# GpSimd multiplies the last pair of output chunks, with an earlier first load and moved norm sums, in a two-layer hybrid decoder step

**Profiler page.** The page is one execution under the profiler, slowest core; times in us unless marked ns, Lnnn a source line. Parts: engine busy times, 40 slices in busy tenths (PEclk is TensorE's granted clock), DMA queues, the critical chain, the costliest instruction groups (busy, mean ns, idle before and its releaser), DMA issues.

```text
span 951.8 us, 18789 instructions
## 1 busy us (share of the span) xinstructions
PE 939.2 (99%) x7942; PEld 893.0 (94%) x7942; DVE 683.3 (72%) x933; ACT 426.2 (45%) x714; POOL 43.4 (5%) x148
## 2 busy tenths in 40 slices
PE   8999999999999999999999999999999999999996
PEld 8899999999989889999999999999999988999996
DVE  6787787866996569674557877787679757786544
ACT  6432453335774145542334225533277643554243
POOL 0000111110010000000000001111101000000000
PEclk9999999999999999999999999999999999999999
DMA  7334222144334463323332442122423451652222
GB/s 278 105 113 145 67 68 67 52 119 148 97 100 164 147 226 129 129 91 113 133 124 71 135 144 59 55 67 61 169 90 117 134 197 60 225 206 69 85 72 100
DMA packets 38421, 112.56 MB, mean 118 GB/s; under 512 B 11104, under 2 KB 14048, under 8 KB 36928
## 3 DMA queue, kind: packets, MB, share of 16 engines
q1 hardware_dynamic: 38080, 110.46, 35.4%
q0 software_dynamic: 256, 0.88, 0.3%
HBM read 93.85 MB, written 17.47 MB: 117 GB/s over the span
## 4 chain that ended last, share of the span: by engine, by line
PE 86%; DVE 7%; ACT 5%; issue 1%; DMA 1%; SPq 0%; DVEq 0%; ACTq 0%
PE acc L564 25%; PE acc L566 24%; PE acc L565 24%; ACT w_hi L955 1%; PE misc L702 1%; ACT decay L1047 1%; DVE w_lo L1242 1%; PE misc L688 1%; PE misc L755 1%; DVE halo L1767 1%; PE misc L777 1%; PE acc L847 1%; PE misc L796 1%; PE misc L827 1%; ACT decay L1054 1%
## 5 line engine op out<-in xcount | busy, mean ns | idle before, releaser
L564 PE MATMUL acc<-hin,w_hi 128*128 128x288 f32 x1504 | 450.9, 300 | 0.3 <-DVE x L1688 0.3
L566 PE MATMUL acc<-hin,w_lo 128*128 128x288 f32 x1504 | 442.9, 295 | 0.0
L565 PE MATMUL acc<-hin,w_hi 128*128 128x288 f32 x1504 | 442.9, 294 | 0.0
L564 PEld LDWEIGHTS acc<-hin,w_hi 128*128 128x128 f32 x1504 | 282.1, 188 | 13.0 <-issue 11.3
L955 ACT ACTIVATE w_hi<-w_raw 128x1024 fp32r<-128x1024 f32 x119 | 125.7, 1057 | 367.8 <-PE acc L566 367.2
L565 PEld LDWEIGHTS acc<-hin,w_hi 128*128 128x128 f32 x1504 | 282.3, 188 | 0.4
L566 PEld LDWEIGHTS acc<-hin,w_lo 128*128 128x128 f32 x1504 | 282.1, 188 | 0.0
L1242 DVE TENSOR_TENSOR w_lo<-w_raw,w_hi 128x1024 fp32r<-128x1024 f32 x119 | 145.5, 1222 | 122.0 <-ACT w_hi L955 121.7
L564 PE MATMUL acc<-mix,w_hi 128*128 128x288 f32 x416 | 123.5, 297 | 1.1 <-DVE mix L1248 0.7
L566 PE MATMUL acc<-mix,w_lo 128*128 128x288 f32 x416 | 122.6, 295 | 0.0
L565 PE MATMUL acc<-mix,w_hi 128*128 128x288 f32 x416 | 122.5, 295 | 0.0
(11 more groups left out here) (223 smaller groups left out, 1058.0 us busy)
## 6 DMA issues: line engine op xcount, KB each, us to landing
w_raw<-in_w SPq DMA_DIRECT2D x119, 512.0 KB, 3.6
decay<-cum_rows SPq DMA_DIRECT2D x8, 1024.0 KB, 6.3
h<-in_ssm SPq DMA_DIRECT2D x16, 512.0 KB, 6.3
out_ssm_s<-h SPq DMA_DIRECT2D x16, 512.0 KB, 6.0
x<-in_x SPq DMA_DIRECT2D x8, 576.0 KB, 6.7
x_kept<-x SPq DMA_DIRECT2D x4, 576.0 KB, 2.8
x<-x_kept SPq DMA_DIRECT2D x4, 576.0 KB, 5.6
out_y<-x SPq DMA_DIRECT2D x8, 288.0 KB, 2.3
```

The lines of the kernel that those rows point to most:

```text
L564: pe.matmul(out, wh, hi, start=k == 0, stop=False)
L565: pe.matmul(out, wh, lo, start=False, stop=False)
L566: return pe.matmul(out, wl, hi, start=False, stop=k == KT - 1)
```

**Timings so far.**

| | before |
|---|---|
| median of 3 runs | 952.84 us (952.79 to 952.85) |
| profiled execution, its own time | 953.56 us |
| its span | 951.8 us |
| PE busy | 939.2 us (99%) |
| DVE busy | 683.3 us (72%) |
| ACT busy | 426.2 us (45%) |
| POOL busy | 43.4 us (5%) |
| granted TensorE clock, mean | 0.999 |
| chain that ended last | PE 86%, DVE 7%, ACT 5%, issue 1%, DMA 1% |

**Computes.**

```python
h = rmsnorm(x, norm_w)
proj = jnp.einsum('bld,de->ble', h, w_in)            # 1024 -> 5648
z, xbc, dt_raw, q, k, v, g_ret, u, g_pool = split_cols(proj, IN_SIZES)
# SSD: causal conv, chunked scan, then the gate and a norm over each of 2 groups
y = y.reshape(bsz, l, SSD_GROUPS, gw) * jax.nn.silu(z).reshape(bsz, l, SSD_GROUPS, gw)
y_ssd = rmsnorm(y, ssd_norm_w.reshape(SSD_GROUPS, gw)).reshape(bsz, l, D_SSD)
# retention and multi-scale pooling give y_ret and y_pool
mix = jnp.concatenate([y_ssd, y_ret, y_pool], axis=-1)
x = x + jnp.einsum('ble,ed->bld', mix, w_out)        # 2048 -> 1024
```

**Modification.**

- Entry: the first pair of x chunks is loaded through ScalarE's DMA queue, ahead of its table load; on SyncE's queue the first weight's first half moves ahead of the dt weights. The first weight's second half is rounded and split before chunk 4 and not before chunk 2. The warm-up has 11 products and not 16.
- Boundary: in layer 1 VectorE adds the square of the last chunk too, and `norm_sum` makes one product per half and not two.
- SSD sums: both are made after chunk 4 of the unit's first half and not after chunk 2.
- End: GpSimd multiplies the last half's last pair of chunks by rstd, with a semaphore of its own; VectorE keeps the three others.

```diff
--- before.py
+++ after.py
@@ -48,7 +48,7 @@
 EARLY = 5
 DT_AT = 3
 DT_W = 32
-WARM = 16
+WARM = 11
 OUT_CHUNKS = D_MODEL // P
 UNITS = U_OUT + 2 * OUT_CHUNKS
 CONV_ORDER = (8, 9, 10, 11, 0, 1, 2, 3, 4, 5, 6, 7)
@@ -290,6 +290,7 @@
         x_new = sem("x_updated", 2 * OUT_CHUNKS)
         sqd = sem("squared", KT)
         sq_add = sem("squares_added", KT - 1)
+        sq_all = sem("last_square_added")
         nsum = sem("norm_sum", 1)
         n_rstd = sem("norm_rstd", 1)
         p_hi = sem("raw_h_high", KT)
@@ -385,6 +386,7 @@
         rstd_half = sem("last_norm_rstd")
         f_out = sem("y_stored")
         f_ok = sem("y_ready")
+        f_ok_last = sem("y_last_pair_ready")
         chain_v, chain_a, chain_p = sem("vector_order"), sem("scalar_order"), sem("pool_order")
 
         def whole(l, u):
@@ -500,13 +502,12 @@
                 sp.wait_ge(*of(x_new, OUT_CHUNKS + 2 * i + 2, 0))
                 sp.dma_start(a["x_kept"][:, 2 * i:2 * i + 2, :], x[:, 2 * i:2 * i + 2, :]).then_inc(x_out[i], 16)
 
+            first, rest = slice(0, KT // 2), slice(KT // 2, KT)
             sp.dma_start(vec[:, :], a["vec"][0]).then_inc(vec_in, 16)
+            sp.dma_start(w_raw[:, 0, first, :], a["w"][0][:, first, :]).then_inc(w0_in, 16)
             sp.dma_start(wdt_all[:, :], a["wdt"][0]).then_inc(dt_in, 16)
-            first, rest = slice(0, KT // 2), slice(KT // 2, KT)
-            for i in range(4):
+            for i in range(1, 4):
                 sp.dma_start(x[:, 2 * i:2 * i + 2, :], a["x"][:, 2 * i:2 * i + 2, :]).then_inc(s_x[i], 16)
-                if i == 0:
-                    sp.dma_start(w_raw[:, 0, first, :], a["w"][0][:, first, :]).then_inc(w0_in, 16)
                 if i == 1:
                     sp.dma_start(w_raw[:, 0, rest, :], a["w"][0][:, rest, :]).then_inc(s_raw[0], 16)
                     load(1)
@@ -537,7 +538,10 @@
             for half in range(2):
                 c = slice(half * HALF, (half + 1) * HALF)
                 for i in range(4):
-                    sp.wait_ge(f_ok, 4 * half + i + 1)
+                    if half == 1 and i == 3:
+                        sp.wait_ge(f_ok_last, 1)
+                    else:
+                        sp.wait_ge(f_ok, 4 * half + i + 1)
                     sp.dma_start(a["y"][:, 2 * i:2 * i + 2, c], x[:, 2 * i:2 * i + 2, c]).then_inc(f_out, 16)
             sp.wait_ge(f_out, 16 * 8)
 
@@ -654,6 +658,13 @@
             def norm_sum(at):
 
                 last = tmp[:, (KT - 1) % 2, :]
+                if at:
+                    pe.wait_ge(sq_all, at)
+                    for half in range(2):
+                        mm = pe.matmul(mb[:, 2 + half, 0:HALF], ones, halves(ssq[:, :])[:, half, :],
+                                       start=True, stop=True)
+                    mm.then_inc(nsum, 1)
+                    return
                 pe.wait_ge(*of(sq_add, KT - 1, at))
                 for half in range(2):
                     pe.matmul(mb[:, 2 + half, 0:HALF], ones, halves(ssq[:, :])[:, half, :], start=True, stop=False)
@@ -910,7 +921,7 @@
                     elif u == S_SST + 4:
                         project(u, lambda: ssd_sums(1, 1), KT)
                     elif u == S_NORM + 3:
-                        project(u, lambda: (ssd_norm_sum(0), ssd_norm_sum(1)), 2)
+                        project(u, lambda: (ssd_norm_sum(0), ssd_norm_sum(1)), 4)
                     elif u == S_RN + 2:
                         project(u, lambda: (ret_norm_sum(2), ret_norm_sum(3)), KT + KT // 2)
                     elif U_GPOOL < u < U_GPOOL + 4 and (u - S_SSD) % 2 == 0:
@@ -1072,6 +1083,7 @@
                     eng.wait_ge(*of(r_S, t))
                 go(act(vtok[0:n, :], mb[0:n, 3, :], ACT.Copy), r_v, t + 1)
 
+            eng.dma_start(x[:, 0:2, :], a["x"][:, 0:2, :]).then_inc(s_x[0], 16)
             eng.preload_act_table_set("natural_log_exp_and_others")
             eng.wait_ge(*of(eps_ok, 1))
             eng.wait_ge(*of(vec_in, 16))
@@ -1079,7 +1091,7 @@
                 if j == 1:
                     eng.wait_ge(w0_in, 16)
                     go(act(w_hi[:, 0, 0:KT // 2, :], w_raw[:, 0, 0:KT // 2, :], ACT.Copy), w0_hi, 1)
-                if j == 2:
+                if j == 4:
                     eng.wait_ge(*of(s_raw[0], 16))
                     go(act(w_hi[:, 0, KT // 2:KT, :], w_raw[:, 0, KT // 2:KT, :], ACT.Copy), w_hid, 1, 0)
                 if j == 4:
@@ -1252,7 +1264,9 @@
 
                 eng.wait_ge(*of(sqd, j + 1, at))
                 settle()
-                if j == 0:
+                if j == KT - 1:
+                    go(V.tensor_tensor(ssq[:, :], ssq[:, :], tmp[:, j % 2, :], ALU.add), sq_all, at, 0)
+                elif j == 0:
                     go(V.tensor_copy(ssq[:, :], tmp[:, j % 2, :]), sq_add, j + 1, at)
                 else:
                     go(V.tensor_tensor(ssq[:, :], ssq[:, :], tmp[:, j % 2, :], ALU.add), sq_add, j + 1, at)
@@ -1690,7 +1704,7 @@
                         if o >= OUT_CHUNKS:
                             if l + 1 < DEPTH:
                                 raw_low(m, l + 1)
-                            if m < KT - 1:
+                            if m < KT - 1 or l + 1 < DEPTH:
                                 add_square(m, l + 1)
                             if not ahead and whole(l, u) + 2 < DEPTH * UNITS:
                                 split(whole(l, u) + 2)
@@ -1812,7 +1826,7 @@
             out_of(0, 2, 0)
             x_of(KT - 1, 1)
             out_of(2, 4, 0)
-            out_of(0, 4, 1)
+            out_of(0, 3, 1)
             lane.close()
 
         @block.gpsimd
@@ -1876,6 +1890,12 @@
                 eng.dma_start(a["pool_o"][l], pso[:, :, :, :]).then_inc(states_out, 16)
                 eng.wait_ge(*of(states_out, 32))
                 eng.wait_ge(*of(halo_used, 16))
+            two = x[:, KT - 2:KT, HALF:TOK]
+            r = halves(rstd[:, :])[:, 1, :].unsqueeze(1).to_broadcast([P, 2, HALF])
+            eng.wait_ge(x_weighted, 4)
+            eng.wait_ge(rstd_half, 2)
+            settle()
+            go(G.tensor_tensor(two, two, r, ALU.mult), f_ok_last, 1)
             lane.close()
 
 def rot_order():
```

**Estimate beforehand.** TensorE, busy 99% of the span, was taken as the bound, so time follows its stalls and removable work. Entry 1.6, boundary 1.0, SSD sums 1.1 and end 0.1 make 3.8 us, from 952.84 to 949.0 us, range 948.1 to 950.6.

**Outcome.** Change in run time: -0.23%.

The changed kernel takes 950.55 us (median of 12 runs, 950.08 to 951.81) against 952.85 us for the kernel before (12 runs, 952.63 to 953.16): ratio 0.9977, interval 0.9969 to 0.9985. That is 2.3 us faster; 3.8 us were forecast, and the time lies 0.05 us under the upper end of the range, 950.6.

The account below looks back on a forecast made before the run.

Parts of the forecast that it names:

- the end: Last multiplies by rstd: VectorE does three instead of four, 0.69 us less; stores issue 0.4 us apart, so 0.1 us gain.
- the entry: Start up to unit 1: earlier first x pair and first weight, five warm-up products fewer; 1.6 us gain.
- the boundary: Layer 1's norm sums: one group of four sum passes goes, VectorE's extra addition fits a 0.70 us gap; 1.0 us gain.
- the SSD sums: TensorE's waits for the squares' low part, two layers: two more chunks ahead cover 0.55 us each; 1.1 us gain.
- case of no gain: Second weight lands no earlier (entry gains 0.3 us), GpSimd's pair takes over 3.5 us, ending 1 us late: about 951.4 us.

**Why the prediction was right in direction and too large.**

The forecast was 3.8 us faster; 2.3 us were measured (952.85 to 950.55). **The main reason is the end, the step that failed.** It was to give 0.1 us and costs 1.1. Put alone on the kernel before, GpSimd's multiply made it slower, 954.0 against 952.85 us, ratio 1.0011 (1.0002 to 1.002). The change is faster all the same, because the entry, the boundary and the SSD sums together take about 3.6 us off the span.

- **The end: sized for two engines side by side, and they took turns.** The forecast put GpSimd's pair at 1.35 us, beside VectorE's three multiplies of 0.69 us each. It named a hindrance between the engines but gave it no price in the sum, and its case of no gain looked for it on GpSimd's side, at over 3.5 us. GpSimd's own time was right: 1.40 us when VectorE read its second operand from elsewhere. But in the changed kernel both engines read x and rstd from SBUF. GpSimd's instruction took 1.78 us, and VectorE's second multiply, which fell into it, 1.95 us instead of 0.75. Three multiplies took 3.29 us, longer than four did before (2.76). Counted from the last rstd, the store of the second pair was issued 1.2 us later, and the stores behind it carried this to the end: before, the last four stores landed 0.79 us apart by the trace, though issued 0.67 us apart, and after the change the last three landed about 0.8 us apart too. From the last rstd to the end of the span that made 7.94 us for 6.80. With a copy of rstd in PSUM for VectorE, VectorE's three took 2.08 us, GpSimd's 1.40, and the stage 6.84 us. So it was neither a semaphore nor GpSimd's speed, but both engines reading SBUF while VectorE read both its operands there. The same 6.84 us show that the help was worth nothing without the hindrance either: the stores still landed about 0.8 us apart.

The kernel before shows the same turn-taking in buffers that the two engines do not share, so it is not a matter of both reading rstd. One GpSimd copy of 15 elements took 0.20 us beside a VectorE instruction that reads one operand from PSUM (misc), and 1.12 us when it began 0.15 us after one that reads both from SBUF; it then ended with that instruction:

```profile
219.00 1.22 DVE L1396 TENSOR_TENSOR xdt_to_end<-misc,token_vecs 128x1024 f32<-128x1024 f32 x1
219.03 0.20 POOL L1846 COPY pool_state_out<-halo 128x15 f32<-128x15 f32 x1 [2.82 <-ACT halo L1002]
...
246.86 1.22 DVE L1242 TENSOR_TENSOR w_lo<-w_raw,w_hi 128x1024 fp32r<-128x1024 f32 x1
247.01 1.12 POOL L1846 COPY pool_state_out<-halo 128x15 f32<-128x15 f32 x1 [27.55 <-DVE pad_eps L1623]
```

GpSimd reads only one operand in these copies. The forecast's price for GpSimd came from copies that nothing held up; these rows of the same profile could have warned it.

- The Trainium skill, "SBUF — State Buffer", section "Who interferes with whom", says that a VectorE instruction with two SBUF inputs contends with a GpSimd instruction that reads SBUF, that one with at most one SBUF input, outside the 2-port modes, does not, and that the shared port pair is an exclusive lock. The traces agree: 1.95 us for a multiply with both operands in SBUF, 2.08 us for three with one in PSUM.
- The Trainium skill, "GPSIMD Engine Reference", section "Elementwise — side-by-side cycle accounting", has about 2.6 cycles per element at 1.2 GHz for two inputs; an estimate from it for 576 elements is 1.25 us, and 1.40 us was measured beside VectorE's multiplies with rstd in PSUM.
- **The entry: too large, 1.6 us forecast, 1.0 us measured, and only in part by the way forecast.** With the entry put back the span was 949.6 us in the median, and 948.6 with it. The forecast counted on TensorE being free about 1 us earlier and on earlier loads. TensorE's first products after the warm-up did start earlier: at 6.55 to 6.87 us in the four profiles with the whole new entry, at 7.61 to 8.07 us in the three with the old one. The first half of the first weight also landed earlier, at 5.48 to 5.73 instead of 6.52 to 6.63 us. Its second half did not: it was issued 0.45 us earlier, but landed at 8.62 to 9.25 us, and at 8.70 and 8.76 us in two executions with the old order. How the 1.0 us divide between the shorter warm-up and the loads was not tried. The size was taken from gaps in one profiled execution, and that one was late: its own time was 953.56 us against a median of 952.84, and its second half landed at 9.50 us. The two other executions with the old order reached the first rstd 0.7 to 0.8 us sooner. With the x pair put first in SyncE's queue instead, and so ahead of the dt weights, the time was 951.47 us, as with the entry put back (951.4); in this order of loads the gain needs the second queue.
- **The boundary: right.** One group of four sum passes less was forecast to give 1.0 us; 0.96 was measured between the marks on either side, and VectorE's added addition held nobody up.
- **The SSD sums: right, and too small.** 1.1 us was forecast from the waits of TensorE's matmuls, about 0.55 a layer. The weight loads of the sums waited longer, 0.8 us a layer, and about 0.8 us a layer was gained where the later place covered the wait whole, 1.6 in all. In the profiled execution of the changed kernel layer 1 gave only 0.14: a weight load that took 8.92 us came late and 0.4 us of wait was left. In four of five other profiles with the later place layer 1 gave 0.7 to 0.8 us, in the fifth 0.25; one more profile with the old place had layer 0 0.45 us longer still.
- **A term that the forecast did not have: time outside the span.** Time less span is 1.80 us in the mean before and 2.12 after, where it varies from 1.75 to 3.21 us. That takes 0.3 us of the gain. It is steady (1.74 to 1.89) with the new end alone, and at 1.78 in the mean with the entry put back, so it comes with the entry; with the x pair on SyncE's queue it varied still. Whether the moved first weight, the shorter warm-up or the later split does it was not tried and stays open.

Put together from these runs and profiles: entry 1.0, boundary 0.96, sums 1.6, end -1.1, outside the span -0.3, which makes 2.2 us; 2.3 were measured. That the time stayed as near to the forecast as it did is partly luck: the sums gave 0.5 us more than was counted on.

**What to carry to other kernels.**

Before giving a slice of VectorE's work to GpSimd, look at where the operands lie: VectorE's multiplies with both operands in SBUF and GpSimd's took turns, and VectorE's second multiply waited 1.2 us; one of VectorE's operands in PSUM made them run side by side here. A GpSimd copy in the same profile that takes several times as long beside one VectorE instruction as beside another is a sign of it. Ask also whether the stage has room: here the stores landed 0.8 us apart, and taking a multiply off VectorE did not shorten the stage even where nothing hindered it. Compare the profiled execution's own time with the median before taking gaps from it, above all gaps that a transfer's landing ends. A chain of stores in one queue is as late as the held-up store at its head, so a pair that is ready early gains nothing behind it.

**What the runs showed of the hardware.**

- GpSimd's multiply of 128x576 fp32 with two SBUF operands took 1.40 us beside VectorE's multiplies with rstd in PSUM and 1.78 us against those with both operands in SBUF; VectorE's own 0.69 us a multiply was the same with rstd in PSUM (2.08 us for three) as in SBUF without GpSimd (2.76 us for four).
- A GpSimd copy of 128x15 fp32 took 0.20 us beside a VectorE instruction with one operand in PSUM and 1.12 us beside one with both in SBUF, with no buffer in common.
- The same first loads in the same order landed 0.7 to 0.8 us apart from one execution to another (second half of the first weight at 9.50, 8.70 and 8.76 us).
- Store issues that wait on nothing followed 0.42 to 0.51 us apart on SyncE's queue, while stores of 288 KB issued 0.67 us apart landed 0.79 us apart.
